# Two and a half modulation vectors in five pauses between layers, and a second tile rounded from its transposes

### What does this kernel compute?

```python
def first_block(x, c, ada_w, ada_b, norm_g, ...):
    for layer in range(DEPTH):
        if layer == n_a:
            kv_cmp, kv_slc, kv_win = build_shared_kv(x, c, ...)       # two vectors of its own
        mod = (jax.nn.silu(c) @ ada_w[layer] + ada_b[layer]).reshape(B, 3, 3, D)   # nine vectors
        h = modulate_pre(x, g[0, 0], mod[:, 0, 0], mod[:, 0, 1])
        y = swiglu_ffn(h, ffn_w_in[layer, 0], ffn_w_out[layer, 0])
        x = gated_post_add(x, y, g[0, 1], mod[:, 0, 2], 0.5)
        h = modulate_pre(x, g[1, 0], mod[:, 1, 0], mod[:, 1, 1])
        y = short_conv_mixer(h, ...) if layer < n_a else nsa_mixer(h, kv_cmp, kv_slc, kv_win, ...)
        x = gated_post_add(x, y, g[1, 1], mod[:, 1, 2], 1.0)
        ...                                                           # and a second feed-forward layer
    return x

def second_block(x, c, ctx, c_ctx, ada_w, ada_b, ...):                # diff attention, ffn, gqa attention, ffn
    mod = (cond_lat @ ada_w[i] + ada_b[i])[:, None, :]                # six vectors a layer, for two streams
```

### What does the change do?

The sparse attention makes three whole vectors and the first half of a fourth, 14 quarters, spread over its 24 steps; its other ten quarters are made in the pauses after sub-layers 0, 1, 2, 4 and 5, two in each, one before and one behind the sum of the late vector there. The first half of such a vector is kept in `ada_row` and the second half added to it; where a half ends, it is copied or summed in the next sub-layer's first steps. The vectors are put in another order, and the ring's places are listed one by one. In the layers where `tight` holds (1, 2, 3, 5 and 6), ScalarE rounds the second tile's first four slices from the transposes in PSUM, with scale and shift in the same instruction; VectorE makes that tile's slices in the order 4 to 7, 0 to 3, GpSimd takes the rest of the first tile's slices 4 to 7 from VectorE, and the first product makes its rest pass behind all the other passes.

```diff
-VECS = [*range(9), 11, 9, 10, 12, 13, *range(14, 25), 28, 29, 30, 25, 26, 27, 31]
+VECS = [*range(9), 20, 11, 9, 10, 12, 13, *range(14, 19), 21, 22, 23, 24, 19, 28, 29, 30, 25, 26, 27, 31]
...
-        add("nsa", io["b_w_in"][0], io["b_w_out"][0], 256, 6, 14, norm_col(1, 1, 0), norm_col(1, 1, 1), one, 5, 1, 4)
+        add("nsa", io["b_w_in"][0], io["b_w_out"][0], 256, 3, 14, norm_col(1, 1, 0), norm_col(1, 1, 1), one, 5, 1, 4)
...
+        halved = [subs[k]["pv"] for k in (1, 4, 5)]
+        seam_loads = {0: (halved[0], (0, 1)), 1: (halved[0], (2, 3)), 2: (halved[1], (0, 1)), 4: (halved[1], (2, 3)), 5: (halved[2], (2, 3))}
...
+        def seam_before(s):
+
+            return seam_loads.get(s["n"] - 1)
...
-        nsa_vec = {1 + n: (n // VEC_UNITS, n % VEC_UNITS) for n in range(6 * VEC_UNITS)}
+        nsa_vec = {1 + 5 * n // 3: (n // VEC_UNITS, n % VEC_UNITS) for n in range(3 * VEC_UNITS + 2)}
...
+                            if k == 0 and i is None and seam_before(s):
+                                load_vec(seam_before(s)[0], *ada_src(seam_before(s)[0]), 1)
...
+            def hi_turned(s, k0, n):
+
+                tag = f"s{s['n']}"
+                act.wait_ge(pe_s, t.at((tag, "tr", 1, 0)))
+                for k in range(k0, k0 + n):
+                    ins = a.activation(h_at(h_hi, s, k, 1), xt(s, 1, k), ACT.Identity, scale=modc[:, s["A"], k:k + 1],
+                                       bias=modv[:, mv(s, 0), k:k + 1])
+                t.done(ins, act_s, (tag, "hi", k0, 1))
...
+                if vi in halved:
+                    dve.wait_ge(dve_s, t.at(("half", vi)))
+                    v.tensor_tensor(ada_row[:, :], bank[z][:, :], ada_row[:, :], ALU.add).then_inc(ada_rowed, 1)
...
+            def vec_half(vi, z=4):
+
+                dve.wait_ge(ada_used, ring_free(ring_at[vi, 1])[1])
+                t.done(v.tensor_copy(ada_row[:, :], bank[z][:, :]), dve_s, ("half", vi))
...
-                if tight(s) and tt == 1:
-                    dve.wait_ge(act_s, t.at((tag, "hi", 4, 0)))
-                    t.done(v.tensor_tensor(h_group(h_lo, s, 4, 4, 0), h32_group(s, 4, 4, 0),
-                                           h_group(h_hi, s, 4, 4, 0).bitcast(F32), ALU.subtract), dve_s, (tag, "lo", 4, 0))
...
-                one = [lambda k=k, tt=tt: affine(s, k, tt, tag) for tt in range(2) for k in range(KC)]
+                one = [lambda k=k, tt=tt: affine(s, k, tt, tag) for tt in range(2) for k in (slices(s) if tt else range(KC))]
...
+                if first and tight(s):
+
+                    for part in range(2):
+                        for k in slices(s) if part else ks:
...
+                            if part == 0:
+                                pe.wait_ge(act_s, t.at((f"s{s['n']}", "hi", group_of(s, k, 1), 1)))
+                                m.matmul(dst[:, 0:T], wh, h_hi[:, h0:h0 + T], start=(k == ks[0]), stop=False)
+                                m.matmul(dst[:, 0:T], wl, h_hi[:, h0:h0 + T], start=False, stop=False)
+                            else:
+                                pe.wait_ge(pool_s, t.at(lo_mark(s, k)))
+                                ins = m.matmul(dst[:, 0:T], wh, h_lo[:, h0:h0 + T], start=False, stop=(k == 3))
...
                     turn(nxt, n_tiles - 2)
+                    seam = seam_loads.get(si)
+                    if seam:
+                        vec_acc(seam[0], None, z0=4 if nxt["xb"] == 0 else 3, qs=seam[1][0:1])
                     if s["late"]:
                         acc_sum(s["v"] + s["late"], pause_bank(nxt))
+                    if seam:
+                        vec_acc(seam[0], None, z0=4 if nxt["xb"] == 0 else 3, qs=seam[1][1:2])
                     if fills(nxt):
                         vec_acc(nxt["v"], 0)
                     if not early_half(nxt):
```

More of the change, by code:

```diff
@@ L37 @@
 FIRST = 2 * VEC_UNITS
-CMP_AT = 14
-VECS = [*range(9), 11, 9, 10, 12, 13, *range(14, 25), 28, 29, 30, 25, 26, 27, 31]
+CMP_AT = 15
+VECS = [*range(9), 20, 11, 9, 10, 12, 13, *range(14, 19), 21, 22, 23, 24, 19, 28, 29, 30, 25, 26, 27, 31]
+CMP = "cmp"
 class Tally:
@@ L170, in rowed, with by_dve, acc_free @@
             return m + 1 - len(made_by_dve(m))
+        def by_dve(v):
+            return v != CMP and any(s["dv"] and s["v"] <= v < s["v"] + s["nvec"] for s in subs)
         def ring_free(n):
[L174 to L178, removed]
+            v, q = ring[n]
+            if by_dve(v):
+                return acc_s, 8 * len(made_by_dve(rv(v))) + 2 * q + 2
+            return ada_used, len([x for x in ring[:n + 1] if not by_dve(x[0])])
+        def acc_free(vi):
+            return 1 + max([rv(v) for v in made_by_dve(rv(vi))], default=1)
         def reduced(v):
@@ L232, in add @@
                      b=N["bstep"], sc=N["silu"], sb=list(N["step"]), g_pre=g_pre, g_post=g_post, weight=weight,
-                     post=g_post is not None, late=4 if nvec == 5 else 1 if kind == "conv" else None, units=steps * parts, bsteps=bsteps)
+                     post=g_post is not None, late=4 if nvec == 5 else 1 if kind == "conv" else None, units=steps * parts, bsteps=bsteps,
+                     pv=N["vec"] + nvec if len(subs) in (1, 4, 5) else None)
             N["unit"] += steps * parts + bsteps
-            N["vec"] += nvec
+            N["vec"] += nvec + (s["pv"] is not None)
             N["chunk"] += 2 * steps if kind in ("ffn", "conv") else 0
@@ L256, in trace @@
         add("ffn", io["ffn_w_gu_2"][1], io["ffn_w_down_2"][1], 256, 1, 29, col_at["norm2_g_2"] + KC, None, one, 11, 2, 11)
+        halved = [subs[k]["pv"] for k in (1, 4, 5)]
+        seam_loads = {0: (halved[0], (0, 1)), 1: (halved[0], (2, 3)), 2: (halved[1], (0, 1)), 4: (halved[1], (2, 3)), 5: (halved[2], (2, 3))}
+        ring = [(v, q) for v in range(2) for q in range(VEC_UNITS)]
+        for s in subs:
+            ring += [(v, q) for v in range(s["v"], s["v"] + s["nvec"]) for q in range(VEC_UNITS)]
+            if s["n"] == 5:
+                ring += [(halved[2], q) for q in range(2)]
+            if s["n"] in seam_loads:
+                ring += [(seam_loads[s["n"]][0], q) for q in seam_loads[s["n"]][1]]
+            if s["n"] == 2:
+                ring += [(CMP, q) for q in range(VEC_UNITS)]
+        ring_at = {x: n for n, x in enumerate(ring)}
         subs = subs[:stop]
+        def seam_before(s):
+            return seam_loads.get(s["n"] - 1)
         def x_mark(si, tt):
@@ L504, in on_act, with slices, lo_groups @@
             return tt == 0 and s["T"] == 256 and (s["n"] == 0 or tight(s) and k >= 4)
-        def lo_second(s, k0, tt):
-            return tight(s) and tt == 0 and k0 == 4
+        def slices(s):
+            return [4, 5, 6, 7, 0, 1, 2, 3] if tight(s) else list(range(KC))
+        def lo_groups(s, tt):
+            g = groups(s, tt)
+            return g[3:] + g[:3] if tight(s) and tt else g
         KEEP = FC * 256
@@ L613, in load_vec @@
                 for q in (2 * half, 2 * half + 1):
-                    n = rv(v) * VEC_UNITS + q
+                    n = ring_at[v, q]
                     s = n % ADA_RING
@@ L647, in load_cmp @@
             def load_cmp(prev, s):
-                for n in (CMP_AT * VEC_UNITS, CMP_AT * VEC_UNITS + 1):
+                for n in (ring_at[CMP, 0], ring_at[CMP, 1]):
                     sp.wait_ge(*ring_free(n - ADA_RING))
@@ L702, in block3 @@
                                 load_unit(u + 2 * k + 1, col_unit(s["w_in"], c1), KC, i, 6)
-                            k_vec = (1, 2) if after_kv(s) and i is None else (0, 2) if s["dv"] else (0, 1)
+                            if k == 0 and i is None and seam_before(s):
+                                load_vec(seam_before(s)[0], *ada_src(seam_before(s)[0]), 1)
+                            k_vec = (1, 2) if (after_kv(s) or seam_before(s)) and i is None else (0, 2) if s["dv"] else (0, 1)
                             if k in k_vec and has_vec(s, i):
@@ L720, in _ @@
                         u += 1
+                        if n == 1:
+                            load_vec(seam_before(s)[0], *ada_src(seam_before(s)[0]), 0)
                         if n in halves:
@@ L733, in _ @@
                             load_unit(u + k, col_unit(s["w_in"], k * WCOL), KC)
+                        if s["kind"] in ("kv", "nsa") and k == 1:
+                            load_vec(seam_before(s)[0], *ada_src(seam_before(s)[0]), 0 if s["kind"] == "kv" else 1)
                         if s["kind"] == "kv" and k == 2:
@@ L741, in _ @@
                                 load_vec(s["v"] + k, *ada_src(s["v"] + k), half)
+                        load_vec(s["pv"], *ada_src(s["pv"]), 0)
             for tt in range(2):
@@ L792, in lo @@
                 pool.wait_ge(act_s, t.at((tag, "hi", k0, tt)))
+                if tight(s) and tt == 1 and k0 < 4:
+                    pool.wait_ge(dve_s, t.at((tag, "h32", k0 + n - 1, tt)))
                 t.done(g.tensor_tensor(h_group(h_lo, s, k0, n, tt), h32_group(s, k0, n, tt),
@@ L813, in _ @@
```

(60 more changed lines are left out.)

9 lines of the change are left out of this document (3 added, 6 removed).

### What did one profiled run look like?

How to read it: one execution, slowest core, us unless ns; L and a number is a source line. 1 busy time by engine, 2 the same in 40 slices (tenths; PEclk the granted TensorE clock), 3 DMA queues, 4 the chain that set the end, 5 groups by cost and what they waited for, 6 DMA issues and landing times.

```text
span 2160.0 us, 33553 instructions
## 1 busy us (share of the span) xinstructions
PE 2059.1 (95%) x13545; PEld 1820.7 (84%) x13545; DVE 1380.7 (64%) x1930; ACT 935.2 (43%) x1405; POOL 102.5 (5%) x150
## 2 busy tenths in 40 slices
PE   5999999999899999889999999999999999899999
PEld 3998898998799976459988997688888788868997
DVE  3768798687868784547865755857455335756444
ACT  4345435344633454444355435843222324454343
POOL 2000000000100001200001000010000001100000
PEclk8999999999999998999999999999999999999999
DMA  9897676887688856756855321024435232315553
GB/s 335 271 314 279 230 291 216 294 304 258 214 274 276 319 168 222 264 177 233 284 178 173 98 98 40 1 101 148 160 124 170 78 108 71 125 59 192 179 175 117
DMA packets 246616, 411.38 MB, mean 190 GB/s; under 512 B 10236, under 2 KB 191957, under 8 KB 246485
## 3 DMA queue, kind: packets, MB, share of 16 engines
q1 hardware_dynamic: 245888, 409.31, 55.2%
q10 hardware_dynamic: 597, 0.23, 0.0%
HBM read 408.47 MB, written 1.05 MB: 190 GB/s over the span
## 4 chain that ended last, share of the span: by engine, by line
PE 79%; DVE 9%; ACT 4%; DMA 4%; issue 2%; SPq 1%; POOL 1%; DVEq 0%; ACTq 0%
PE bank L2104 19%; PE bank L2004 14%; PE bank L2006 14%; PE bank L2005 14%; PE bank L2181 2%; PE bank L2183 2%; PE bank L2182 2%; DVE w_lo L1291 2%; DMA ada<-in_ada_w 2%; DVE gate_b L1338 1%; PE bank L1950 1%; DMA stage<-in_ffn_w_in 1%; ACT w_hi L839 1%; PE bank L1974 1%; PE bank L2388 1%
## 5 line engine op out<-in xcount | busy, mean ns | idle before, releaser
L1291 DVE TENSOR_TENSOR w_lo<-stage,w_hi 128x2048 fp32r<-128x2048 f32 x255 | 583.2, 2293 | 438.5 <-ACT w_hi L839 438.0
L839 ACT CAST w_hi<-stage 128x2048 fp32r<-128x2048 f32 x255 | 486.2, 1908 | 628.4 <-PE bank L2104 211.5
L2004 PE MATMUL bank<-h_hi,w_hi 128*128 128x256 f32 (+1 forms) x2336 | 698.1, 299 | 2.6 <-ACT mid L1035 2.6
L2005 PE MATMUL bank<-h_lo,w_hi 128*128 128x256 f32 (+1 forms) x2336 | 695.4, 298 | 0.0
L2006 PE MATMUL bank<-h_hi,w_lo 128*128 128x256 f32 (+1 forms) x2336 | 695.4, 298 | 0.0
L2004 PEld LDWEIGHTS bank<-h_hi,w_hi 128*128 128x128 f32 x2336 | 447.6, 192 | 16.0 <-issue 3.6
L2005 PEld LDWEIGHTS bank<-h_lo,w_hi 128*128 128x128 f32 x2336 | 447.7, 192 | 12.3
L2006 PEld LDWEIGHTS bank<-h_hi,w_lo 128*128 128x128 f32 x2336 | 447.4, 192 | 12.5
L2104 PE MATMUL bank<-w_hi,h_hi 128*128 128x512 f32 x776 | 244.9, 393 | 9.4 <-DVE h_lo L1300 7.9
L2104 PE MATMUL bank<-w_lo,h_hi 128*128 128x512 f32 x776 | 243.8, 391 | 0.0
L2104 PE MATMUL bank<-w_hi,h_lo 128*128 128x512 f32 x776 | 243.3, 391 | 0.0
(11 more groups left out here) (256 smaller groups left out, 2019.8 us busy)
## 6 DMA issues: line engine op xcount, KB each, us to landing
ada<-in_ada_w SPq DMA_DIRECT2D x114, 1024.0 KB, 6.0
stage<-in_ffn_w_in SPq DMA_DIRECT2D x88, 1024.0 KB, 9.1
stage<-in_ffn_w_out SPq DMA_DIRECT2D x44, 1024.0 KB, 5.1
stage<-in_ffn_w_gu SPq DMA_DIRECT2D x44, 1024.0 KB, 5.2
stage<-in_ffn_w_down SPq DMA_DIRECT2D x22, 1024.0 KB, 5.0
stage<-in_a_w_in SPq DMA_DIRECT2D x12, 1024.0 KB, 7.9
stage<-in_diff_w_in SPq DMA_DIRECT2D x12, 1024.0 KB, 5.2
ada<-in_kv_ada_w SPq DMA_DIRECT2D x8, 1024.0 KB, 5.7
```

The costliest lines, as they stand in the source:

```text
L839: a.copy(w_hi[:, s, :], stage[:, s, :]).then_inc(hi_done, 1)
L1291: v.tensor_tensor(w_lo[:, s, :], stage[:, s, :], w_hi[:, s, :].bitcast(F32), ALU.subtract).then_inc(lo_done, 1)
L2004: m.matmul(dst[:, 0:T], wh, h_hi[:, h0:h0 + T], start=(k == ks[0]), stop=False)
L2005: m.matmul(dst[:, 0:T], wh, h_lo[:, h0:h0 + T], start=False, stop=False)
```

### How fast was the old version?

| | before |
|---|---|
| time, median of 3 runs | 2168.22 us (2164.18 to 2172.76) |
| the profiled execution | 2161.73 us, its span 2160.0 us |
| TensorE (PE) busy | 2059.1 us, 95% |
| VectorE (DVE) busy | 1380.7 us, 64% |
| ScalarE (ACT) busy | 935.2 us, 43% |
| GpSimd (POOL) busy | 102.5 us, 5% |
| read from memory | 408.47 MB, mean 190 GB/s |

### What was predicted before the run?

TensorE was taken to bound the kernel at both places the change touches. The terms 18 + 7.3 + 4 - 2.5 - 3.4 gave about 23 us less, 2145 us, with 2133 to 2156 us as the range.

### Faster or slower?

Faster: a run takes 0.68% less time than it did.

The change takes 2154.52 us (median of 4 runs, 2153.56 to 2155.04) where the kernel before, beside it, took 2169.89 us (4 runs, 2164.18 to 2172.76): a ratio of 0.9932, 95% interval 0.991 to 0.9954, about 15 us less. The profiled execution of the change has a span of 2151.7 us, 8.3 us less than the profiled one of before; that one had been faster than all the timed runs of before, and the fourth experiment shows where such a difference lies.

A forecast was written before the change was run, and what follows sets the result against it.

The forecast's parts named there:

- the sparse attention would give 18 us: Sparse attention: quarters 12.0 us, sums 3.4 us and waits 6 us leave TensorE's queue; 3 us given back for softmax.
- the five pauses between layers would give 5 us net: Pauses between layers: rounding gains 7.3 us and faster tile turning 4 us, less 2.5 us for quarters and 3.4 us for sums.
- the forecast's terms for the vectors: Attention and pauses: 18 us gained in attention, 4 us by faster turning, less 2.5 us for quarters and 3.4 us for sums.
- the rounding, forecast at 7.3 us of gain: Five pauses: GpSimd takes VectorE's 1.46 us subtraction, ScalarE rounds straight from the transposes; 7.3 us less in all.
- The quarters cost nothing in the pauses: Five pauses: two quarters, 2.4 us, just fit TensorE's 2.60 us idle; 0.5 us a pause, 2.5 us, counted for the remainder.
- the feared 5 us of waiting in each of five pauses: Pauses: quarters wait for a buffer and land late, transposes wait some 5 us each; about 2180 us, slower given 0.04.
- The clock term: Pauses: a busier TensorE may turn the second tile faster than the 1.97 us after idle, 4 us gained in all.
- The 3.4 us counted for the sums: Pauses: three sums moved out of the attention now stand among full products, costing 3.4 us.

The follow-up runs named there:

- the fourth experiment: The kernel before, unchanged, profiled for a second trace: 2165.83 us, span 2164.1 us, attention's stretch 180.92 us instead of 175.64 us.

### Why was the prediction right in its sum and wrong in one half?

The forecast was 2145 us, with 2133 to 2156 as its range, against 2154.52 us measured. It was made of two halves: the sparse attention would give 18 us, and the five pauses between layers would give 5 us net. The first came, the second turned into a loss. That the sum stayed in its range is partly luck, for two misses went opposite ways: with the vectors moved and the rounding left as it was the kernel took some 20 us less than the kernel before, where the forecast's terms for the vectors add up to 16 us, and the rounding, forecast at 7.3 us of gain, cost time on top of it.

**The attention gave its 18 us.** The step was: ten weight quarters of 1.2 us, three sums of 1.15 us and most of 7.4 us of waits for transfers leave TensorE's queue there, less 3 us for softmax waits that show sooner. In the two profiled executions the attention's stretch fell from 175.64 to 157.81 us, 17.8 us; its vector products fell from 28.8 to 19.0 us (9.8 us and not 12.0, for each that is left takes 0.77 us instead of 0.68 us), their waits for transfers from 7.4 us to none, the sums from 6.9 to 4.3 us, and 3.5 us of waits for ScalarE's evacuation, ahead of the value products, are new. In a second execution of the kernel before, its attention took 180.92 us at a granted clock of 0.84, where the first had 0.88, so 18 us is the low end of what the traces give. The timed gain of 15 us is larger than the 8.3 us between the two profiled executions because the kernel before spreads in this way.

**The quarters cost nothing in the pauses.** The step was: two quarters of 1.2 us just fit into 2.60 us of idle, with half a microsecond a pause left over. Between the first and the second tile's transposes lay 5.37 us before and 5.37 us after in the first pause, 5.10 and 5.09 us in the second. The transfers were there in time; the feared 5 us of waiting in each of five pauses did not occur. Behind one pause something was lost that the sum did not have: in all four kernels with the vectors moved the weights of layer 3 landed 2 us later, and layers 3 and 4 took 2 to 4 us longer than before.

**The clock term came by another way.** The step was: a busier TensorE turns the tile faster than in 1.97 us, 4 us in all. The transposes did take 1.09 us instead of 1.97 us, but with the vectors moved alone the first product of the next layer started no sooner for it (8.19 us from the first transposes in both). What came sooner was the product after it, at 11.78 us instead of 13.45 us, because the first product ran at the higher clock level: the granted clock over the first pause was 1.00 where it had been 0.63.

**The step that failed is the rounding's 7.3 us.** It read: VectorE's subtraction of 1.46 us leaves the chain, so each of five pauses is 1.46 us shorter. The first product did start 1.53 us earlier (6.66 us from the first transposes instead of 8.19 us), by ScalarE's rounding: with the subtraction given back to VectorE it started at 6.66 us too. But a first product is done only when the rest of the last slice is there (what rounding left over of the last channels of the layer's input), and GpSimd makes that. The subtraction was moved onto GpSimd, whose last slice then started 0.13 us after VectorE's weight split (the subtraction that takes the rest of a weight unit) of 2.31 us. It took 2.77 us instead of 0.73 us, TensorE stood idle some 2.35 us ahead of layers 1, 2, 3, 6 and 10 (the rounding acts ahead of layer 10 too, which the forecast did not count) and 0.30 us ahead of layer 5, and in the first pause the next product started at 13.44 us, where it had started before. In the first two pauses a stretch at the lower of TensorE's clock levels followed (products 0.21 us apart instead of 0.12 us). So layers 1 and 2 came out 1.7 and 3.4 us longer than before instead of shorter.

Even with nothing in GpSimd's way the path through the pause does not shorten by 1.46 us: in the first pause GpSimd's last slice ended at 11.02 us with the rounding and at 11.31 us without it, and in the others the difference was 0.3 us too. The next product came 0.4 us sooner ahead of layers 1, 3 and 5, and 1.1 to 2.0 us sooner ahead of layers 2, 6 and 10, where without the rounding TensorE ran at the lower clock level for 3.4 to 6.8 us. The 1.46 us were not VectorE's own price either: the same subtraction takes it 0.69 us elsewhere, and here it began 0.48 us behind one of GpSimd's of 1.39 us. What the forecast read as VectorE's work was for the larger part a hold-up between the two engines.

**The main cause, by its own run.** The change gained 15 us because ten quarters and three sums left the attention (17.8 us less there in the traces), and it gained no more because VectorE's weight split held up GpSimd's last slice. With one wait added, so that VectorE's split starts behind that slice, and all else as in the change, the slice took 0.74 us, TensorE's wait in the first pause fell from 2.35 to 0.30 us, layers 1 and 2 were 3.5 us shorter each, and the kernel took 2139.98 us, a ratio of 0.9874 (0.9837 to 0.991) to the kernel before, where the change has 0.9932 (0.991 to 0.9954). With the vectors moved and the rounding left as it was, the kernel took 2145.12 us, 0.9909 (0.9887 to 0.9931): none of its four runs was above 2147.57 us and none of the change's below 2153.56 us, though the two intervals overlap. So as it stands the rounding half most likely takes away gain; put alone into the kernel before it gave 0.9987 (0.9971 to 1.0003), nothing that can be told. Whether the rounding with the added wait is faster than no rounding is not shown (0.9874 and 0.9909, with overlapping intervals). Ahead of layer 10, where no vector was moved, the next product came at 12.37 us before, at 13.16 us with the change and at 11.11 us with the wait.

The Trainium skill, on the page SBUF — State Buffer in the section on who interferes with whom, says that a VectorE instruction with two inputs in SBUF and a GpSimd instruction that reads SBUF contend for a shared port, and that whichever starts first holds it for its whole length while the other is blocked, not slowed. The trace agrees: GpSimd's slice, begun 0.13 us into the split, ended 0.59 us after it (249.23 against 248.64 us), a little less than its own length of 0.73 us; and where GpSimd began first by 0.18 us, its slice took 0.75 us and VectorE's split 2.72 us instead of 2.29 us.

**The size of it is not settled to the microsecond.** Between the trace of the change and that with the added wait lie 9.7 us: 7.0 us in layers 1 and 2 and 2.1 us in layer 10 (205.8 and 203.7 us), which begin with the hold-up, and 1.7 us in layers 7 to 9, which the wait does not touch, less 1.7 us in layers 3 and 4. The ratios differ by 0.58%, some 12 us, and their intervals touch; the timed runs do not overlap (2134.91 to 2143.72 us and 2153.56 to 2155.04 us). In layers 3 and 4 the wait was gone and the stretch no shorter (255.04 us against 253.36 us): one later wait of TensorE for VectorE grew from 1.0 to 3.9 us, and TensorE went on 30.16 us after the first transposes in both, so what the pause gained was lost there. In layer 6 the two are alike (205.64 and 205.52 us), 2 us more than before, while with the subtraction given back to VectorE it took 204.25 us; why is open. The 3.4 us counted for the sums were not measured apart: no run took a sum out by itself.

### What carries over to other kernels?

Follow a chain to the last thing that its consumer waits for: an earlier first operand gains little when the last one comes from another engine. Before an instruction's time is taken as its price, compare it with the same shape elsewhere in the trace: the 1.46 us that the forecast meant to save were 0.69 us, as a mean, in 67 other places. Before work is moved from VectorE to GpSimd, look in the timeline at which two-input VectorE instruction runs when GpSimd's last instruction would start; 0.13 us decided between 0.73 and 2.77 us here, and a wait on the long one repaired it. Compare a kernel's own traces before a stretch is explained: the same attention took 175.6 and 180.9 us at two granted clocks.

### What did the runs show of the hardware?

- Holding up goes by who starts first: GpSimd's 128 x 256 subtraction took 0.72 to 0.76 us alone or at least 0.17 us ahead of VectorE's 128 x 2048 subtraction, and 2.77 to 2.79 us when it started 0.10 to 0.38 us behind it; VectorE's took 2.27 to 2.31 us alone and 2.68 to 2.72 us when it started 0.17 to 0.19 us behind GpSimd's.
- It goes the other way too: VectorE's 128 x 512 subtraction took 0.69 us as a mean of 67 and 1.46 us when it started 0.48 us behind GpSimd's of 1.39 us.
- In the first pause the granted clock over the stretch to the next product was 0.63 with 2.60 us of idle in it and 1.00 with small products there instead; the same transposes behind it took 1.97 and 1.09 us. It did not hold everywhere: in the four kernels with filled pauses 18 of 20 second tiles took 1.09 us, and two took 1.57 and 1.73 us.
- The kernel before spread over 14.6 us (2157.84 to 2172.39 us in one set of seven runs); in its two traces the difference lay in the attention, with the same work and about as much waiting for transfers (7.4 and 6.5 us) but a granted clock of 0.88 and 0.84.
